# A transformer block's product-key experts: 256 gathered rows per token against a dense pass over all 16,384 experts

## The chip, the cores and the metric

The kernel runs on one core of one Trainium2 chip, in f32 throughout. The metric is the device time of one execution in microseconds, the median of several runs. Where the text speaks of a profile, one execution was recorded by the hardware profiler. TensorE (PE) does matrix products, VectorE (DVE) and ScalarE (ACT) work on elements and read PSUM, GpSimd (POOL) works on elements in SBUF and issues gathers, and SyncE (SP) issues the plain loads.

## The reference

256 tokens of width 1024 pass through three blocks: a mixer with pooling and convolution followed by the experts, a block of gated linear attention with a feed-forward layer, and a block of sparse attention with a feed-forward layer. The change concerns the experts of the first block:

```python
q = (hb @ w_q).reshape(PEER_TOKEN_BLOCK, PEER_HEADS, 2, PEER_HALF)          # 8 heads, 2 halves of 128
s = jnp.einsum('thpc,hpkc->thpk', q, sub_keys).astype(jnp.float32)          # 128 keys each
top_s, top_i = lax.top_k(s, PEER_TOPK)                                      # 16 of each half
cand_s = top_s[:, :, 0, :, None] + top_s[:, :, 1, None, :]                  # 256 sums
fin_s, fin_pos = lax.top_k(cand_s, PEER_TOPK)                               # 16 experts a head
idx = jnp.take_along_axis(cand_i, fin_pos, axis=-1)                         # key i * 128 + key j
gates = jax.nn.softmax(fin_s, axis=-1)
act = jax.nn.gelu(jnp.einsum('thkd,td->thk', expert_u[idx], hb))
return jnp.einsum('thk,thkd->td', gates * act, expert_v[idx])
```

Each token so uses 128 of the 16,384 experts; `expert_u` and `expert_v` hold a row of 1024 numbers for each.

## The kernel before, in words

The program is written engine by engine, each engine's list in the order in which the code stands, joined by semaphores. Activations lie transposed: 128 partitions of the width, 8 tiles (`KT`) of 256 tokens.

Weights flow through a ring in SBUF (`wring`, 4 slots). The table `STREAM` says in which order, `USED` when a slot is free. TensorE's small results go round four PSUM banks; `GROUPS` lists the groups in order and says whether ScalarE or VectorE empties each. `begin` waits until the bank's last group has been emptied, and `done` reports a full one. Four more banks (`wide`) hold longer sums.

The expert stage works on units: a unit is one head of one half of the tokens (128), 16 units in all. For a unit VectorE selects the 16 experts of each token in 13 steps (`select`: maxima, their places, the 256 sums, and again). GpSimd then issues 16 gathers (`gather`, L503), one for each rank: row `idx` of a table in which u and v of an expert stand side by side, 8 KB for each of 128 tokens, 1 MB a gather, into one of 8 buffers (`G`). For each rank VectorE multiplies u with the token's row and sums (`weigh`, L1388), ScalarE takes two such dots through Gelu and, when VectorE has multiplied in the gate, writes the weight on a diagonal (L663, `arena<-cst,arena`), and TensorE adds diagonal times v to a sum of 128 tokens x 1024 in two banks (L2110, two matmuls of 512 columns a rank). The queries and scores of later heads and the projections of the memory (`between`) stand between these on TensorE. The first half of the tokens is served first: its output projection, norm and queries are computed alone (L1931, L2063) before those of the second half. At the end sums are transposed back (`back`) and added to the residual, and the first groups of the next block (`gla_lr`, `mean_mix0`, `gla_qk0`) are computed by halves of the tokens.

In the feed-forward layers (`ffn`) the down projection sums over all 22 tiles in the wide banks; four matmuls with zeros (L2288) start these sums.

## Time and profile before

| | us |
|---|---|
| median of 3 runs | 1613.24 |
| lowest, highest | 1611.41, 1617.57 |
| span of the profiled execution | 1608.7 |
| TensorE busy in it | 1490.8 (93%) |
| VectorE busy | 944.0 (59%) |
| GpSimd busy | 597.0 (37%) |
| ScalarE busy | 412.9 (26%) |

The page gives no time of the profiled execution beside its span; the median of the runs is 4.5 us above the span. A matmul's busy time in the profile overlaps with its neighbour's, so rates are read from the start of one group to the start of the next.

### The profile page before, as it was taken

To read this page: it belongs to the slowest core of one execution; us is meant where nothing else is said; L and a number is where in the kernel's file an instruction comes from. 1 tells how busy PE (TensorE), PEld (TensorE's weight loads), DVE (VectorE), ACT (ScalarE), POOL (GpSimd) and SP (SyncE) were. 2 spreads that over 40 slices of the span, in tenths; PEclk is the share of its full clock that TensorE was granted. 3 is DMA by queue.
4 is the path that set the end of the run, shared out by engine and by line. 5 is a ranking of instruction groups with operands and counts; after the bars stand their busy time and mean duration, and the time that the engine had idled before them with its cause. 6 is when DMAs were issued, how large, how long until landed. Compare 5 with 4: busy or idle time off the path is not lost.

```text
span 1608.7 us, 22053 instructions
## 1 busy us (share of the span) xinstructions
PE 1490.8 (93%) x7680; PEld 1122.0 (70%) x7682; DVE 944.0 (59%) x2391; ACT 412.9 (26%) x1006; POOL 597.0 (37%) x525
## 2 busy tenths in 40 slices
PE   8999899989899877777799999999999999999997
PEld 7999845554445323223247788999998888899997
DVE  5652587666766776676457734555553145555554
ACT  2110223222222232222115521121123145311112
POOL 4860234334344444443333105555520000455551
PEclk9999999999999999999999999999999999999999
DMA  8464699999999999999994227444424220544431
GB/s 334 157 232 166 256 427 427 426 411 427 427 423 426 425 427 427 427 427 390 426 399 163 76 100 283 166 163 170 139 107 156 105 79 1 213 168 157 157 130 39
DMA packets 63383, 420.63 MB, mean 261 GB/s; under 512 B 7340, under 2 KB 7788, under 8 KB 16812
## 3 DMA queue, kind: packets, MB, share of 16 engines
q0 software_dynamic: 38560, 277.19, 41.5%
q1 hardware_dynamic: 24736, 142.35, 24.8%
q8 instruction: 47, 0.77, 0.2%
q14 instruction: 40, 0.33, 0.1%
HBM read 417.28 MB, written 3.45 MB: 262 GB/s over the span
## 4 chain that ended last, share of the span: by engine, by line
PE 66%; DMA 20%; issue 5%; DVE 4%; POOL 3%; ACT 2%; SPq 0%; POOLq 0%; DVEq 0%
DMA arena<-uv_dram,arena 18%; PE bank L2309 15%; PE wide L2349 9%; PE wide L2110 9%; PE bank L1841 6%; PE bank L1867 4%; PE bank L1960 2%; PE bank L1931 2%; POOL arena L503 2%; PE bank L2476 2%; PE bank L1921 2%; PE bank L2277 2%; PE bank L1818 2%; ACT arena L663 1%; PE bank L2132 1%
## 5 line engine op out<-in xcount | busy, mean ns | idle before, releaser
L2110 PE MATMUL wide<-arena 128*128 128x512 f32 x1024 | 473.0, 609 | 95.7 <-ACT arena L663 95.5
L2110 PEld LDWEIGHTS wide<-arena 128*128 128x128 f32 x1024 | 189.7, 193 | 356.5 <-issue 194.2
L1388 DVE CUSTOM_DVE_ANT_0 arena<-arena,wide 128x1024 f32<-128x1024 f32 x256 | 312.5, 1221 | 191.4 <-DMA arena<-uv_dram,arena 186.5
L503 POOL DMA_INDIRECT arena<-uv_dram,arena x256 | 259.4, 1013 | 405.3 <-PE wide L2110 287.8
L663 ACT ACTIVATE arena<-arena 128x2 f32<-128x2 f32 (+4 forms) x205 | 72.2, 354 | 532.8 <-DVE arena L1388 413.4
L1602 DVE SCALAR_TENSOR_TENSOR arena<-arena,prm 128x255 f32<-128x255 f32 (+1 forms) x152 | 126.0, 849 | 55.6 <-ACT arena L663 55.5
L2349 PE MATMUL wide<-arena,wring 128*128 128x256 f32 x704 | 158.6, 379 | 0.0
L2349 PEld LDWEIGHTS wide<-arena,wring 128*128 128x128 f32 x704 | 130.9, 190 | 16.2
L1636 DVE TENSOR_TENSOR arena<-bank,arena 128x128 f32<-128x128 f32 x266 | 73.9, 290 | 105.2 <-PE bank L2309 101.6
L514 POOL TENSOR_TENSOR arena<-arena 128x512 f32<-128x512 f32 x15 | 20.2, 1349 | 280.8 <-ACT arena L663 280.1
L663 ACT ACTIVATE arena<-bank 128x128 f32<-128x128 f32 (+8 forms) x101 | 40.4, 402 | 303.2 <-PE bank L2309 104.5
L2309 PE MATMUL bank<-arena 128*128 128x128 f32 x912 | 108.0, 275 | 0.0
L530 POOL TENSOR_TENSOR arena<-wring 128x512 f32<-128x512 f32 x38 | 48.3, 1272 | 158.0 <-PE bank L2309 153.7
L2309 PEld LDWEIGHTS bank<-arena 128*128 128x128 f32 x912 | 104.9, 192 | 0.0
L663 ACT ACTIVATE arena<-cst,arena 128x128 f32<-128x128 f32 x256 | 88.8, 394 | 41.2 <-DVE arena L1409 40.5
L1841 PE MATMUL bank<-hT,wring 128*128 128x256 f32 x384 | 84.9, 380 | 1.6 <-DVE hT L1149 1.6
L1841 PEld LDWEIGHTS bank<-hT,wring 128*128 128x128 f32 x384 | 72.3, 190 | 12.2 <-DVE hT L1149 2.4
L2309 PE MATMUL bank<-hT,wring 128*128 128x128 f32 x608 | 80.2, 275 | 0.0
L2309 PEld LDWEIGHTS bank<-hT,wring 128*128 128x128 f32 x608 | 76.9, 192 | 2.0
L663 ACT ACTIVATE arena<-arena,prm 128x256 f32<-128x256 f32 x76 | 41.5, 593 | 113.9 <-DVE arena L1636 113.9
L1818 PE MATMUL bank<-arena,wring 128*128 128x256 f32 x224 | 51.7, 391 | 7.7 <-DMA wring<-win_dram 7.7
L533 POOL TENSOR_TENSOR arena<-arena,wring 128x512 f32<-128x512 f32 x38 | 54.5, 1435 | 0.0
(288 smaller groups left out, 2118.0 us busy)
## 6 DMA issues: line engine op xcount, KB each, us to landing
wring<-ffn_dram SPq DMA_DIRECT2D x43, 1024.0 KB, 5.0
wring<-ffn_dram SPq DMA_DIRECT2D x44, 512.0 KB, 3.5
wring<-win_dram SPq DMA_DIRECT2D x15, 1024.0 KB, 5.3
wring<-wout_dram SPq DMA_DIRECT2D x12, 1024.0 KB, 4.8
wring<-wq_dram SPq DMA_DIRECT2D x5, 1024.0 KB, 7.6
wring<-mix_dram SPq DMA_DIRECT2D x4, 1024.0 KB, 5.3
arena<-uv_dram,arena POOLq DMA_INDIRECT x256, 12.0
wring<-memkv_dram SPq DMA_DIRECT2D x4, 1024.0 KB, 9.4
```

The costliest lines, as they stand in the source:

```text
L503: pool.indirect_dma_start(out=G[:, n % NBUF, :], out_offset=None, in_=a["uv"], in_offset=bass.IndirectOffsetOnAxis(ap=idx[:, u, r:r + 1], ...
L533: TT_(s2, s1, a11, ALU.subtract).then_inc(w_sums, 1)
L663: return nc.scalar.activation(o, i, func, scale=scale, **kw)
L1388: V.tensor_tensor_reduce(out=G[:, n % NBUF, 0:D], in0=G[:, n % NBUF, 0:D], in1=wide[:, 0:2, :].rearrange("p a b -> p (a b)"), scale=1.0, s ...
L1602: return V.scalar_tensor_tensor(out=fy[:, k % 2, c, sh:S], in0=src, scalar=w_, in1=fy[:, k % 2, c, sh:S], op0=ALU.mult, op1=ALU.add)
L1636: V.tensor_tensor(o, own, i, ALU.add).then_inc(joined, 1)
L1818: ins = MM(b[:, m * S:(m + 1) * S], w[:, (m * KT + k) * 128:(m * KT + k + 1) * 128], src[:, k, :], start=k == 0 and m == 0, stop=k == KT - ...
L1841: ins = MM(b[0:rows, m * S:(m + 1) * S], w[:, (m * kt + k) * width:(m * kt + k) * width + rows], src[:, k, :], start=k == 0, stop=k == kt - 1)
L1867: ins = MM(o, a_[:, q * 128:(q + 1) * 128], b_[:, q, :], start=q == 0, stop=q == 3)
L2110: ins = MM(wide[:, 2 + h, :], diag[:, n % 4, e, :], G[:, r % NBUF, D + 512 * h:D + 512 * (h + 1)], start=r % (HEADS * TOPK) == 0, stop=r % ...
L2309: ins = MM(o, a_[:, q * 128:(q + 1) * 128], b_[:, q, :], start=q == 0, stop=q == 3)
L2349: ins = MM(wide[:, m // 2, (m % 2) * S:(m % 2 + 1) * S], w[:, (16 + m) * 128:(17 + m) * 128], fh[:, k % 2, :], start=False, stop=last and ...
```

## The change

The gathers go. Every expert is computed for every token. `TILES` = 128 tiles of 128 experts (all i for one j: expert 128 i + j) are taken by twos, 64 duos. The U pass (`hidden_duo`) computes both tiles of a duo for all 256 tokens, 16 matmuls of 256 columns, and ScalarE writes Gelu of them into a table `wexp` of 256 x 16,384 numbers that fills the arena. The gates of a token form a 128 x 128 matrix: GpSimd makes a matrix with the gate where key i is the chosen one (`pick_i`, 128 ranks by 128 keys, one tensor_scalar for a token), ScalarE (tokens 0 to 127) or VectorE (128 to 255) one with a 1 where key j is (`pick_j`), and TensorE multiplies the two. Four tokens make a quad, which fills a wide bank; the picks of two quads (`HOLD`) stand ready at a time. `QUADS_AFTER` sets the places of the 64 quads among the duos: quads of the first half after duos 14 to 35, of the second after duos 38 to 62, at an even rate. After a quad VectorE multiplies its gates onto the duos that have been computed (`quad`), and ScalarE writes the gates of those to come into the table (`quad_rest`); a later duo is then multiplied onto these (`weigh`). The selections of a half must be complete before a turn (`turn_chosen`, after duos 12 and 36), which transposes the chosen keys and gates. The V pass (`value_rows`) then sums table times v for 128 tiles, 8 matmuls of 256 columns each, in the four wide banks.

Around it: the output projection, queries and scores are computed for both halves at once, the memory projections stand among them, the leading groups of the next block come after the V pass for all tokens, the pooling maps have a load of their own (`group_w`), and the zero matmuls of the feed-forward layers go (the first product starts the sum).

The diff, cut to its core:

```diff
-          ("memkv", 4, 2048), ("glalr", 1, 128), ("glaqk", 3, 2048), ("glamq", 1, 2048), ("glav", 2, 3072), ("glag", 3, 2048),
+STREAM = [("win", 16, 2048), ("mix", 4, 2048), ("wout", 4, 2048), ("memkv0", 2, 2048), ("wq", 7, 2048), ("memkv1", 2, 2048),
+          ("eu", DUOS, 2048), ("ev", DUOS, 2048),
...
+TURN_AT = (12, 36)
+QUADS_AFTER = [[] for _ in range(DUOS)]
+for _g in range(QUADS):
+    QUADS_AFTER[14 + _g * 21 // 31 if _g < QUADS // 2 else 38 + (_g - QUADS // 2) * 24 // 31].append(_g)
+TOKENS_AT = [4 * sum(len(_q) for _q in QUADS_AFTER[:_p]) for _p in range(DUOS)]
...
-                    pool.indirect_dma_start(out=G[:, n % NBUF, :], out_offset=None, in_=a["uv"],
-                                            in_offset=bass.IndirectOffsetOnAxis(ap=idx[:, u, r:r + 1], axis=0),
...
+            for t in range(S):
+                half, q = divmod(t, 128)
+                if q == 0:
+                    pool.wait_ge(freed[ACT_], TAKEN[GROUP0[f"turn{half}"]])
+                if t % 4 == 0 and t >= 4 * HOLD:
+                    pool.wait_ge(q_full, t // 4 - HOLD + 1)
+                nc.gpsimd.tensor_scalar(pick_i[:, t % (4 * HOLD), :], iota, turned_[half][:, 0, q:q + 1],
+                                        turned_[half][:, 2, q:q + 1], ALU.is_equal, ALU.mult).then_inc(pick_i_in, 1)
...
+            def gelus(p):
+
+                n = TOKENS_AT[p]
+                b = full(f"eu{p}").rearrange("p (j t) -> p j t", j=2)
+                if n == 0:
+                    copy(by_tile[:, 2 * p:2 * p + 2], b.rearrange("p j (a t) -> p j a t", a=TT), func=ACT.Gelu).then_inc(freed[ACT_], 1)
+                    return
+                for t in range(TT):
+                    m = min(max(n - 128 * t, 0), 128)
+                    if m < 128:
+                        copy(wexp[:, t, 2 * p:2 * p + 2, m:128], b[:, :, 128 * t + m:128 * t + 128], func=ACT.Gelu)
+                copy(b[:, :, 0:n], b[:, :, 0:n], func=ACT.Gelu).then_inc(e_gelu, 1)
...
+                copy(wexp[:, half, 2 * p + 2:TILES, q:q + 4], b[:, 2 * p + 2:TILES, :]).then_inc(q_kept, 1)
...
+            def picks_j(g):
+
+                if g >= HOLD:
+                    act.wait_ge(q_full, g - HOLD + 1)
+                o = 4 * (g % HOLD)
+                for e in range(4):
+                    steps(copy(pick_j[:, o + e, :], iota, func=ACT.Abs, bias=turned_[0][:, 1, 4 * g + e:4 * g + e + 1]))
+                steps.join()
+                copy(pick_j[:, o:o + 4, :], pick_j[:, o:o + 4, :], func=ACT.Relu, scale=-1.0, bias=1.0).then_inc(pick_j_in, 1)
...
+                for g in QUADS_AFTER[p]:
+                    quad_rest(g, p)
+                    if g + HOLD < QUADS // 2:
+                        picks_j(g + HOLD)
...
-                    V.tensor_tensor_reduce(out=G[:, n % NBUF, 0:D], in0=G[:, n % NBUF, 0:D],
...
+                V.tensor_tensor(pick_j[:, o:o + 4, :], iota.unsqueeze(1).broadcast_to([128, 4, 128]),
+                                turned_[1][:, 1, q:q + 4].unsqueeze(2).broadcast_to([128, 4, 128]), ALU.is_equal).then_inc(pick_j_in, 1)
...
+                dve.wait_ge(e_gelu, sum(TOKENS_AT[o] > 0 for o in range(p + 1)))
+                dve.wait_ge(q_done, n // 4)
+                for t in range(1 if n <= 128 else 2):
+                    m = min(n - 128 * t, 128)
+                    w = wexp[:, t, 2 * p:2 * p + 2, 0:m]
+                    ins = V.tensor_tensor(w, b[:, :, 128 * t:128 * t + m], w, ALU.mult)
+                ins.then_inc(freed[DVE_], 1)
...
+                dve.wait_ge(q_full, g + 1)
+                dve.wait_ge(q_kept, g + 1)
+                w = wexp[:, half, 0:2 * p + 2, q:q + 4]
+                V.tensor_tensor(w, wide[:, g % 4, :].rearrange("p (t j) -> p j t", t=4)[:, 0:2 * p + 2, :], w, ALU.mult).then_inc(q_done, 1)
...
+            for n in range(4):
+                dve.wait_ge(ev_sum, n + 1)
+                V.tensor_tensor(xT[:, 2 * n:2 * n + 2, :], wide[:, n, :].rearrange("p (a t) -> p a t", a=2),
+                                xT[:, 2 * n:2 * n + 2, :], ALU.add).then_inc(added, 1)
                 add_groups.n += 1
...
+                dve.wait_ge(added, add_groups.n)
+                for k in range(2 * n, 2 * n + 2):
+                    V.tensor_scalar(xgm[:, k, :], xT[:, k, :], fin[:, 2, k:k + 1], None, ALU.mult).then_inc(gained0, 1)
...
+            def hidden_duo(p):
+
+                w = slot("eu", p)
+                b = begin(f"eu{p}")
+                for e in range(2):
+                    for k in range(KT):
+                        ins = MM(b[:, e * S:(e + 1) * S], w[:, (e * KT + k) * 128:(e * KT + k + 1) * 128], hT[:, k, :],
+                                 start=k == 0, stop=k == KT - 1)
...
+                if g >= 4:
+                    pe.wait_ge(q_done, g - 3)
+                pe.wait_ge(pick_j_in, g + 1)
+                pe.wait_ge(pick_i_in, 4 * g + 4)
+                for e in range(4):
+                    o = 4 * (g % HOLD) + e
+                    ins = MM(wide[:, g % 4, 128 * e:128 * e + 128], pick_i[:, o, :], pick_j[:, o, :], start=True, stop=True)
+                ins.then_inc(q_full, 1)
+
+            for p in range(DUOS):
+                hidden_duo(p)
+                if p in TURN_AT:
+                    turn_chosen(TURN_AT.index(p))
+                for g in QUADS_AFTER[p]:
+                    quad(g)
+
+            def value_rows(j, m, w):
+
+                o = (j % 2) * D + m * 128
+                return MM(wide[:, m // 2, (m % 2) * S:(m % 2 + 1) * S].rearrange("p (a t) -> p a t", a=TT), w[:, o:o + 128],
+                          by_tile[:, j], start=j == 0 and m % 2 == 0, stop=j == TILES - 1 and m % 2 == 1)
...
+            pe.wait_ge(q_done, QUADS)
...
+                for j in (2 * p, 2 * p + 1):
+                    for m in range(KT):
+                        ins = value_rows(j, m, w)
+                ins.then_inc(ev_used, 1)
...
+            for q in range(4):
+                for j in range(TILES - 4, TILES):
+                    for m in (2 * q, 2 * q + 1):
...
-                            ins = MM(wide[:, 2 + h, :], diag[:, n % 4, e, :], G[:, r % NBUF, D + 512 * h:D + 512 * (h + 1)],
-                                     start=r % (HEADS * TOPK) == 0, stop=r % (HEADS * TOPK) == HEADS * TOPK - 1)
-                        ins.then_inc(v_used, 1)
...
+            lead("gla_lr", 1, 16, slot("glalr", 0))
...
+            lead("gla_qk0", 2, 128, slot("glaqk", 0))
...
-                for n in range(4):
-                    MM(wide[:, n, :], zero[:, 0:128], zero[:], start=True, stop=False)
```

How the change moves instructions. The lists count a program's instructions, which the trace shows as two records for an f32 matmul. TensorE in the expert stage, before (L2110: diagonals times v; L1960: half a query projection; L1952: scores; L1931: queries of one half of the tokens):

```order
L2110 MATMUL wide<-arena 128x512 x8
L1931 MATMUL bank<-hT,wring 128x128 x16
L2110 MATMUL wide<-arena 128x512 x4
L1952 MATMUL bank<-wring,arena 128x128 x4
L2110 MATMUL wide<-arena 128x512 x12
L1960 MATMUL bank<-hT,wring 128x256 x8
```

And now, from the last memory projection on (L1891) to the first quads (L1929: U tiles; L1938: the turn; L1949: quads):

```order
L1908 MATMUL bank<-wring,arena 128x128 x4
L1891 MATMUL bank<-wring,arena 128x256 x16
L1929 MATMUL bank<-hT,wring 128x256 x208
L1938 MATMUL bank<-cst,arena 128x128 x3
L1929 MATMUL bank<-hT,wring 128x256 x32
L1949 MATMUL wide<-wring 128x128 x8
L1929 MATMUL bank<-hT,wring 128x256 x16
L1949 MATMUL wide<-wring 128x128 x4
```

The projections stand ahead of the U tiles, where they stood between the gathered ranks.

TensorE at the end of the stage, before (L2036: transposes back; L2053 and L2044: leading groups of the next block; L2220: its first gate matmul):

```order
L2110 MATMUL wide<-arena 128x512 x12
L2036 MATMUL wide<-cst,arena 128x128 x8
L2053 MATMUL bank<-arena,wring 16x128 x8
L2044 MATMUL bank<-arena,cst 128x128 x8
L2053 MATMUL bank<-arena,wring 128x128 x16
L2220 MATMUL bank<-arena,prm 96x256 x4
```

And now (L1962: the V pass; L1989 and L1997: the leading groups; L2096: the gate matmul):

```order
L1949 MATMUL wide<-wring 128x128 x4
L1929 MATMUL bank<-hT,wring 128x256 x16
L1962 MATMUL wide<-arena,wring 128x256 x1024
L1989 MATMUL bank<-arena,wring 16x256 x8
L1997 MATMUL bank<-arena,cst 128x256 x8
L1989 MATMUL bank<-arena,wring 128x256 x16
L2096 MATMUL bank<-arena,prm 96x256 x4
```

The transposes back are gone, and the leading groups have all tokens' columns behind the last matmul of the V pass.

GpSimd in the stage, before:

```order
L607 TENSOR_TENSOR arena<-arena 128x2x128 x3
L503 DMA arena<-uv_dram,arena 128x2048 x256
L617 TENSOR_TENSOR arena<-xT 128x8x128
L620 TENSOR_TENSOR arena<-arena 128x2x128 x3
L617 TENSOR_TENSOR arena<-xT 128x8x128
L620 TENSOR_TENSOR arena<-arena 128x2x128 x3
L626 DMA arena<-reset_dram 96x2048
```

And now:

```order
L500 TENSOR_TENSOR arena<-arena 128x512 x3
L598 TENSOR_SCALAR wring<-wring 128x128 x256
L603 TENSOR_TENSOR arena<-xT 128x512 x4
L607 TENSOR_TENSOR arena<-arena 128x512 x3
L609 DMA arena<-reset_dram 96x2048
```

256 gathers give way to 256 picks, one for a token.

## Rows read from the trace of the kernel before

**Rows 1.** The page, the span in 40 equal slices: TensorE, its clock, and bytes moved.
```profile
PE   8999899989899877777799999999999999999997
PEclk9999999999999999999999999999999999999999
GB/s 334 157 232 166 256 427 427 426 411 427 427 423 426 425 427 427 427 427 390 426 399 163 76 100 283 166 163 170 139 107 156 105 79 1 213 168 157 157 130 39
```

**Rows 2.** Busy time: stretch, length, engines (instructions), TensorE clock, DMA share, GB/s.
```profile
148.60:855.33 706.73, 609.18 (x2007) 322.71 (x2005) 470.02 (x1296) 188.25 (x506) 269.70 (x267) 0.99 0.96 401
```

**Rows 3.** The waits of 190 to 845 us: who for whom, total, times, longest.
```profile
POOL arena L503 <- PE wide L2110: 287.8, 106, 7.7
...
DVE arena L1388 <- DMA arena<-uv_dram,arena: 186.5, 236, 3.7
...
PE wide L2110 <- ACT arena L663: 95.5, 75, 5.0
```

**Rows 4.** Timeline of TensorE: start, duration, line, operation, records; idle time ahead.
```profile
148.82 14.45 PE L1931 MATMUL bank<-arena,wring 128*128 128x128 f32 x128
163.11 2.84 PE L2063 MATMUL bank<-arena,wring 128*128 128x128 f32 x24
...
187.11 1.04 PE L1942 MATMUL wide<-cst,hT 128*128 128x128 f32 x8
187.98 3.74 PE L1931 MATMUL bank<-hT,wring 128*128 128x128 f32 x32
...
219.70 3.62 PE L1960 MATMUL bank<-hT,arena 128*128 128x256 f32 x16
223.16 7.03 PE L2110 MATMUL wide<-arena 128*128 128x512 f32 x16
...
855.33 1.96 PE L2220 MATMUL bank<-arena,prm 16*96 16x256 f32 x8
...
858.19 13.98 PE L1841 MATMUL bank<-hT,wring 128*128 128x256 f32 x64
872.00 5.32 PE L2132 MATMUL bank<-wring,hT 128*128 128x384 f32 x16
```

**Rows 5.** The page, DMA issues: count, KB each, median us to landing.
```profile
wring<-ffn_dram SPq DMA_DIRECT2D x43, 1024.0 KB, 5.0
```

**Rows 6.** Busy time while the first weights load, 10 to 20 us.
```profile
10.00:20.00 10.00, 10.00 (x44) 8.66 (x43) 4.29 (x6) 0.51 (x2) 2.18 (x2) 1.00 1.03 427
```

**Rows 7.** GpSimd by line and form: count, busy us, mean ns, idle before.
```profile
L530 POOL TENSOR_TENSOR arena<-wring 128x512 f32<-128x512 f32 x38 | 48.3, 1272 | 158.0 <-PE bank L2309 153.7 <-DMA wring<-ffn_dram 4.3
...
L635 POOL TENSOR_TENSOR arena<-arena 96x1024 f32<-96x1024 f32 x8 | 17.2, 2156 | 26.7 <-DVE arena L1502 17.3 <-DVE arena L1482 9.4
...
L620 POOL TENSOR_TENSOR arena<-arena 128x256 f32<-128x256 f32 x6 | 4.4, 728 | 0.5
```

**Rows 8.** ScalarE by line and form.
```profile
L663 ACT ACTIVATE arena<-cst,arena 128x128 f32<-128x128 f32 x256 | 88.8, 394 | 41.2 <-DVE arena L1409 40.5 <-DVE arena L1406 0.5 <-PE wide L2110 0.2
...
L663 ACT ACT_TABLE_LOAD x29 | 37.2, 1283 | 5.8 <-DVE arena L1701 5.3
...
L663 ACT ACTIVATE arena<-arena 128x512 f32<-128x512 f32 x12 | 7.2, 622 | 12.3 <-DMA arena<-invcnt_dram 7.4 <-DVE arena L1239 4.9
```

**Rows 9.** Timeline of VectorE, first and last instruction of one head's selection.
```profile
170.08 0.49 DVE L1328 MAX8 arena<-arena 128x8 f32<-128x128 f32 x2 [0.74 <-ACT arena L663]
...
179.70 0.17 DVE L1378 SCALAR_TENSOR_TENSOR arena<-arena 128x16 uint32<-128x16 f32 x1 [0.15 <-DVE arena L1374]
```

**Rows 10.** VectorE by line and form: an add of 512 columns from PSUM.
```profile
L1269 DVE TENSOR_TENSOR xT<-bank,xT 128x512 f32<-128x512 f32 x8 | 5.5, 687 | 26.4 <-PE bank L2277 18.9 <-PE bank L2476 7.5
```

**Rows 11.** TensorE by line and form: the zero matmuls.
```profile
L2288 PE MATMUL wide<-zero 128*128 128x512 bf16 x6 | 1.6, 379 | 0.1
```

**Rows 12.** Busy time of a sparse and a dense stretch, columns as in rows 2.
```profile
320.00:330.00 10.00, 5.04 (x10) 1.93 (x9) 6.31 (x23) 0.90 (x3) 2.76 (x3) 0.80 1.02 429
...
1000.00:1200.00 200.00, 200.00 (x1442) 190.30 (x1441) 111.10 (x247) 39.03 (x85) 98.35 (x76) 1.00 0.46 159
```

More of the change, by code:

```diff
@@ L1313, in join @@
[L1313 to L1321 removed]
+            add_groups("wout", xg0, P("g_ffn", 0, 8))
+            inverse("mean_ffn")
+            V.tensor_tensor(qTa[:, 0:2, :], halves(full("wqa")), rstd[:].unsqueeze(1).broadcast_to([128, 2, S]), ALU.mult)\
+                .then_inc(freed[DVE_], 1)
@@ L1450, in _ @@
[L1450 to L1462 removed]
+                        ins = V.tensor_reduce(chosen[:, t, p, 16 * h:16 * h + 16], oh[:, 16 * p:16 * p + 16], X, ALU.add)
@@ new lines, in turn_chosen, with quad @@
+            def turn_chosen(half):
+                b = begin(f"turn{half}")
+                pe.wait_ge(chosen_ready, half + 1)
+                for q in range(3):
+                    ins = nc.tensor.transpose(b[:, 128 * q:128 * q + 128], chosen[:, half, q, :], ident)
+                done(ins)
+            def quad(g):
+                if g >= 4:
[6 more added lines that the diff above has]
+                ins.then_inc(q_full, 1)
@@ new lines, in _, with lead @@
+            for q in range(4):
+                for j in range(TILES - 4, TILES):
+                    for m in (2 * q, 2 * q + 1):
+                        ins = value_rows(j, m, last[j // 2 - DUOS + 2])
+                ins.then_inc(ev_sum, 1)
+            def lead(stage, tiles, rows, w):
+                b = begin(stage)
+                for m in range(tiles):
+                    for k in range(KT):
+                        if m == 0:
+                            pe.wait_ge(gained0, k + 1)
+                        ins = MM(b[0:rows, m * S:(m + 1) * S], w[:, (m * KT + k) * rows:(m * KT + k + 1) * rows], xgm[:, k, :],
+                                 start=k == 0, stop=k == KT - 1)
+                done(ins)
```

775 lines of the change are left out of this document (278 added, 497 removed).

## The prediction, made before the result was known

> **What bounds the kernel now.** I read the page first, then the expert stage by itself. The page's lines in 40 slices show the DMA engines full at 421 to 427 GB/s from about 200 to 760 us, while TensorE's share falls to seven tenths [rows 1]. The stage from the first output-projection matmul of the mixer (148.82 us) to the first gate matmul of the next block (855.33 us) lasts 706.5 us, and in it 401 GB/s are moved [rows 2, 4]. The list of waits says the same: VectorE waits 186.5 us for gathered rows, GpSimd waits 287.8 us for a buffer, and TensorE waits 95.5 us behind ScalarE's diagonals [rows 3]. So the expert stage is bound by 256 gathers of 1 MB each; TensorE has air in it, and the queries and memory projections are hidden in that air. Outside the stage TensorE is the bound (busy throughout in 1000 to 1200, [rows 12]), and there the change touches nearly nothing.
>
> **How long a matmul instruction takes.** This carries the whole sum. A program's f32 matmul stands in the trace as two records: the half projection has 8 instructions in the order and 16 records in the trace, 3.46 us from its start to the next group's [rows 4]. From the long runs [rows 4]: 64 records of 256 columns fill 858.19 to 872.00, so 13.81 / 32 = 0.4316 us an instruction; 128 records of 128 columns fill 148.82 to 163.11, so 14.29 / 64 = 0.2233 us. Transposes have one record each, 8 in 0.87 us [rows 4].
>
> **The sum.** Of the stage's old work nothing stays as it was: gathers, dots, diagonals, their 512 value instructions, and the transposes of h and of the output go. What TensorE has to do from the same starting point to the same end is now one serial list, in instructions of 256 columns:
> - output projection 64, first queries 16, mean 2, memory 64, queries 112: 258, which is 111.3 us;
> - U pass, 64 pairs of tiles by 16: 1024, which is 442.0 us;
> - V pass, 128 tiles by 8: 1024, which is 442.0 us;
> - the three leading groups of the next block, 8 + 8 + 16 = 32: 13.8 us.
>
> To these come 32 score matmuls and 256 gate matmuls of 128 columns, 288 x 0.2233 = 64.3 us (57.2 of it gates), and 6 transposes, 0.7 us. Together 1074.1 us against 706.5, so +367.6 us. All of it lies on TensorE, one behind the other, and so on the path. The DMA side of it is light: each pair of tiles is 1 MB (2048 f32 columns) per 16 instructions, 6.9 us; one such load lands in 5.0 us, 427 GB/s were reached in a stretch fed by the SP queue, and the ring has four slots [rows 5, 6]. 1 MB per 6.9 us is 152 GB/s. What the gather's end frees, the bandwidth, is used by nobody.
>
> **What must keep up with TensorE, so that the sum holds.** Between duos 14 and 35 there are 32 quads in 22 duos, so a duo has 6.91 + 32/22 x 0.89 = 8.2 us; between 38 and 62, 32 in 25 and 8.05 us; the worst case is two quads after one duo, 8.7 us.
> - GpSimd makes four 128x128 tensor_scalars a quad; no row shows one. From both sides: its tensor_tensor of 128x256 takes 0.728 us and of 96x1024 2.16 us [rows 7], and less than nothing cannot be, since it only adds. By the nearest row I take at most 0.73. From behind duo 14 to behind duo 35 TensorE has 21 x 6.91 + 32 x 0.89 = 173.6 us, in which GpSimd makes the picks of 30 quads (two stand ready): it may take 173.6 / 120 = 1.45 us before TensorE waits. With the near row it is hidden, cost 0; with the 128x512 row, 1.27 us, as well.
> - ScalarE in the first half: Gelu in three pieces at 0.4 each, and a quad's four 128x128 activates (0.35 apart by 88.8 / 256), one of 128x512 at 0.62, and the copy of the rest at some 0.5, between these two [rows 8]. That is 1.2 + 1.45 x 2.7 = 5.1 us a duo: hidden. The picks for the next quads are built after the last ones, before the next Gelu, and with 6.6 us in the worst case ScalarE is back in time.
> - VectorE: one head's selection takes 170.08 to 179.87, 9.8 us [rows 9]. The first half's eight heads, 78 us, start behind scores_0 at about 192 and must end before the first turn, which TensorE reaches at 148.8 + 111.3 + 7.1 + 13 x 6.91 = 357 us. The second half's eight heads come three steps per quad, some 2.5 us, with 0.3 to 0.5 for the quad's product and 0.4 for the pair's, in proportion to 0.687 us for 512 columns [rows 10]: 0.4 + 1.45 x 3 = 4.8 us a duo. Behind picks in the second half (0.7) it is less.
> - The waits that the change adds on TensorE: chosen_ready at both turns. The second is the close one: after quad 31 VectorE ends the gates through an Exp with a table load (1.28 us [rows 8]), a chain of some 6.5 us, and duo 36 gives 6.9. Cost 0 to 1. Behind a turn that waits stand all later U tiles. q_done = 64 before the V pass has duo 63 as its cover (6.9 us against 2).
> - End of the V pass: its last quarter frees 2 of 8 row blocks; the add (0.69 us, [rows 10]) and two gains of half that width are covered by the first six k of the leading matmul, 2.6 us. GpSimd's last square and three adds there are serial, 4 x 1.3 us [rows 7], and needed 13.8 us later. In the two feed-forward layers eight zeroing matmuls go, six of them seen, 1.6 us [rows 11]; this I set against 1.6 us for the small waits together.
>
> **The time.** Profiled span 1608.7 + 367.6 = 1976.3 us. The median of the runs is 1613.24, 4.5 us above the span (launch and end lie around it), so 1980.8: I predict 1981 us, slower by 23%. Its own range is 1974 (no waits, the zeroing matmuls saved, and 0.430 an instruction) to 1992 (10 us of small waits).
>
> **Rivals.**
> 1. *GpSimd is the bound.* If its tensor_scalar takes not 0.7 but 2.16 us (the largest row), the picks of 30 quads take 120 x 2.16 = 259 us per half, where TensorE has 173.6 and (24 duos, 32 quads) 194.3: +85 and +65, 2131 us. It begins at 1.45 us. For it: nothing shows this operation, and it has two per-row scalars. Against: one streamed input and a quarter of the columns of the 1.27 us row. 5%.
> 2. *Strided copies are the bound.* VectorE and ScalarE read the quad's bank, and write the big table, with a step of 128 elements; the rows have operands side by side at 0.62 and 0.69 us for 512 [rows 8, 10]. Hidden until the step costs about eight times as much: then ScalarE has 1.2 + 1.45 x (2.2 + 2.8) = 8.5 us a duo and adds some 5 us; at twelve times ScalarE adds 50 and VectorE in the second half another 45, about 2075 us. 5%.
> 3. *The clock falls.* In the gather stage the granted clock was 0.80 in a stretch in which TensorE was busy half of the time; in the dense stretch 1000 to 1200 it was 1.00 [rows 12]. The new stage has no such gaps unless rival 1 or 2 makes them. A tenth of the U pass at the 1.2 GHz level would add 44 us, 2025 us. 3%.
> 4. *The other side: an instruction is one record's time.* If the two records of an f32 matmul were one pass seen twice, or if the new forms issued at the record rate of 0.2158 us, the list would halve to 537 us and the kernel would be faster, 1613.2 - 169.5 = 1444 us. It decides at 706.5 / 2488 = 0.284 us an instruction (128-column ones counted half). The loads would then need 304 GB/s, which the queue has shown. Against: 3.46 us for 8 instructions cannot be read another way. 2%.
> 5. *Work outside the stage gets shorter or the same number by accident*, so that nothing is measurable: 1%.
>
> The Trainium skill, "TensorE: Matmul & The Clock Gate", section "Back-to-back issue gap", gives a warm gap of N / 2.4 + 2.5 ns, 109 ns for 256 columns; by it alone TensorE's list would be some 270 us, the 134 MB of tables would take 314 us at the queue's 427 GB/s, and rival 4 would be right in its sign. The row says 0.4316, four times as much; the skill's "FP8 and Floating Point Precision", section "TensorE Precision Notes", has true FP32 as four passes, and with that the row agrees.
>
> The Trainium skill, "SBUF — State Buffer", section "Door 1: The DMA port swizzle", speaks for rival 2: each access that crosses to a new 16-byte line pays a penalty, and in PSUM the line is two f32. It gives no number, and no row of before has such a step.
>
> **Chances.** The forecast 84%, the rivals 5, 5, 3, 2 and 1. The range runs from 1972 to 2020, since waits can only add and the unknown rates of GpSimd and of the strided operands reach upward; what is left out, over 2020 mostly, is about 14%. Within 0.5% (8 us, what a measurement of this kernel tells from no change) 1%, faster 2%, slower 97%.
>
> **What would show it.** Right: a U pass of about 499 us with the gates in it and a V pass of 442 us, TensorE at 98% or more and at clock 1.00 in both, about 155 GB/s in the V pass, no waits of TensorE for GpSimd, ScalarE or VectorE over 5 us in all, and records of 0.216 us. GpSimd's TENSOR_SCALAR of 128x128 well under 1.45 us. Wrong: TensorE waiting for a GpSimd row in the first half (rival 1), for q_done or for pick_j (rival 2), clock under 1.00 in a dense stretch (rival 3), a V pass of 221 us (rival 4).

## The result, and the profile after

| | us |
|---|---|
| median of 4 runs, after | 1979.48 (1978.80 to 1980.27) |
| median of 4 runs, before, same chip | 1615.4 (1611.41 to 1619.97) |
| ratio | 1.225, 95% interval 1.2216 to 1.2284 |
| span of the profiled execution, after | 1978.3 (its time 1980.15) |

Predicted were 1981 us and a span of 1976.3. (The title's 256 rows per token are 256 gathers for the whole stage; with two halves of the tokens that is 128 rows for each token.) The page after, busy time and instructions of each engine, then the share of TensorE, its clock, and what was moved, in 40 slices:

```profile
PE 1956.7 (99%) x10928; PEld 1751.4 (89%) x10928; DVE 695.2 (35%) x1842; ACT 374.1 (19%) x910; POOL 557.5 (28%) x524
...
PE   8999999999999999999999999999999999999998
...
PEclk9999999999999999999999999999999999999999
...
GB/s 301 162 197 128 141 140 157 139 128 128 128 140 136 129 128 142 156 149 149 149 153 157 158 149 151 89 107 261 163 164 152 109 141 114 1 181 160 159 159 43
```

Where [rows 1] had a plateau at 427 GB/s with TensorE at seven tenths, there is now a TensorE without a gap and DMA engines at a third of that. TensorE's timeline after, at the stage's start, at the first turn and the first quads, and at the seams of the passes (L1868 output projection, L1929 U tiles, L1938 turn, L1949 gates of a quad, L1962 V pass, L1989 and L1997 leading groups, L2096 the next block's first gate matmul):

```profile
148.84 27.79 PE L1868 MATMUL bank<-arena,wring 128*128 128x256 f32 x128
...
267.36 12.90 PE L1929 MATMUL bank<-hT,wring 128*128 128x256 f32 x59
...
357.15 0.49 PE L1938 MATMUL bank<-cst,arena 128*128 128x128 f32 x3
357.47 13.98 PE L1929 MATMUL bank<-hT,wring 128*128 128x256 f32 x64
371.29 1.95 PE L1949 MATMUL wide<-wring 128*128 128x128 f32 x16
...
551.82 0.49 PE L1938 MATMUL bank<-cst,arena 128*128 128x128 f32 x3
...
767.22 32.97 PE L1962 MATMUL wide<-arena,wring 128*128 128x256 f32 x152
...
1209.34 3.19 PE L1989 MATMUL bank<-arena,wring 128*16 128x256 f32 x14
1212.80 0.60 PE L1989 MATMUL bank<-arena,wring 128*16 128x256 f32 x2 [0.27 <-DVE arena L1399]
...
1223.89 1.96 PE L2096 MATMUL bank<-arena,prm 16*96 16x256 f32 x8
```

From start to start: the stage 148.84 to 1223.89 is 1075.05 us (706.51 before), the U pass with its gates 767.22 - 267.36 = 499.9, the V pass 442.1. The only idle time in the stage is 0.27 us. The rest of the kernel is 754.4 us long in this execution, 753.4 before. The windows of the V pass and of the rest (columns as in [rows 2]):

```profile
767.22:1209.34 442.12, 442.12 (x2050) 388.93 (x2048) 7.22 (x11) 4.59 (x8) 3.29 (x3) 1.00 0.42 148
...
1223.89:1978.30 754.41, 742.74 (x4723) 670.87 (x4722) 391.88 (x926) 202.42 (x455) 248.37 (x192) 1.00 0.40 136
```

So all of the time came from one place: the list of TensorE's instructions in the expert stage, at clock 1.00. What is left for the runs: is a float32 instruction really several passes; are the gates on the path; how far are GpSimd and the loads from being the bound; what is the even rate of the quads worth; and was the stage before indeed bound by the gathers.

### The profile page after: what moved, and what is told of

It is laid out like the page before. It is cut to its first block, busy times and chain, and to the rows that moved or that the text cites. A ratio compares the mean times of both kernels' runs of the same rounds, so it can differ in the third digit from the quotient of the medians.

```text
span 1978.3 us, 27415 instructions
## 1 busy us (share of the span) xinstructions
PE 1956.7 (99%) x10928; PEld 1751.4 (89%) x10928; DVE 695.2 (35%) x1842; ACT 374.1 (19%) x910; POOL 557.5 (28%) x524
## 4 chain that ended last, share of the span: by engine, by line
PE 96%; DVE 1%; DMA 1%; POOL 1%; SPq 0%; issue 0%; ACT 0%; DVEq 0%; POOLq 0%
PE bank L1929 22%; PE wide L1962 22%; PE bank L2183 12%; PE bank L1778 8%; PE wide L2223 8%; PE bank L1804 4%; PE wide L1949 3%; PE bank L2350 1%; PE bank L1859 1%; PE bank L2153 1%; PE bank L1868 1%; PE bank L1755 1%; PE bank L2008 1%; PE wide L2296 1%; DMA arena<-invcnt_dram 1%; PE wide L2329 1%
## 5 line engine op out<-in xcount | busy, mean ns | idle before, releaser
L1929 PE MATMUL bank<-hT,wring 128*128 128x256 f32 x2048 | 450.3, 379 | 0.0
L1962 PE MATMUL wide<-arena,wring 128*128 128x256 f32 x2048 | 442.2, 379 | 0.0
L1962 PEld LDWEIGHTS wide<-arena,wring 128*128 128x128 f32 x2048 | 389.1, 190 | 52.9
L1929 PEld LDWEIGHTS bank<-hT,wring 128*128 128x128 f32 x2048 | 385.4, 190 | 50.4
L598 POOL TENSOR_SCALAR wring<-wring 128x128 f32<-128x128 f32 x256 | 217.3, 862 | 351.5 <-ACT wring L646 199.0
L646 ACT ACTIVATE arena<-bank 128x512 f32<-128x512 f32 (+19 forms) x188 | 68.2, 379 | 675.7 <-PE bank L1929 349.0
L2223 PE MATMUL wide<-arena,wring 128*128 128x256 f32 x704 | 158.6, 379 | 0.0
L2223 PEld LDWEIGHTS wide<-arena,wring 128*128 128x128 f32 x704 | 130.9, 190 | 16.2
L1778 PE MATMUL bank<-hT,wring 128*128 128x256 f32 x608 | 135.6, 382 | 2.8 <-DVE hT L1110 2.8
L603 POOL TENSOR_TENSOR arena<-xT 128x512 f32<-128x512 f32 x4 | 4.3, 1082 | 458.7 <-DVE xT L1394 458.7
L1778 PEld LDWEIGHTS bank<-hT,wring 128*128 128x128 f32 x608 | 115.5, 192 | 19.3 <-DVE hT L1110 3.6
L1341 DVE TENSOR_TENSOR arena<-bank,arena 128x256 f32<-128x256 f32 (+11 forms) x74 | 23.3, 344 | 254.3 <-ACT bank L646 167.9
L2183 PEld LDWEIGHTS bank<-hT,wring 128*128 128x128 f32 x608 | 76.9, 192 | 2.0
```

The costliest lines, as they stand in the source:

```text
L598: nc.gpsimd.tensor_scalar(pick_i[:, t % (4 * HOLD), :], iota, turned_[half][:, 0, q:q + 1], turned_[half][:, 2, q:q + 1], ALU.is_equal, AL ...
L646: return nc.scalar.activation(o, i, func, scale=scale, **kw)
L1778: ins = MM(b[0:rows, m * S:(m + 1) * S], w[:, (m * kt + k) * width:(m * kt + k) * width + rows], src[:, k, :], start=k == 0, stop=k == kt - 1)
L1929: ins = MM(b[:, e * S:(e + 1) * S], w[:, (e * KT + k) * 128:(e * KT + k + 1) * 128], hT[:, k, :], start=k == 0, stop=k == KT - 1)
L1962: return MM(wide[:, m // 2, (m % 2) * S:(m % 2 + 1) * S].rearrange("p (a t) -> p a t", a=TT), w[:, o:o + 128], by_tile[:, j], start=j == 0 ...
L2183: ins = MM(o, a_[:, q * 128:(q + 1) * 128], b_[:, q, :], start=q == 0, stop=q == 3)
```

## The experiments

Each run stands beside runs of the kernel before on its chip (medians 1611.6 to 1612.0 us); "after" is the 1979.48 us above. Spans are compared with the span of 1978.3. The kernel before had a median of 1615.4 us beside "after", some 3.5 us more than beside these runs, so a difference of medians to "after" is good to about that.

### Every one-hot row twice (e1_pick2)

```diff
-                nc.gpsimd.tensor_scalar(pick_i[...], iota, ...).then_inc(pick_i_in, 1)
+                for again in range(2):
+                    if again:
+                        pool.wait_ge(picked, t + 1)
+                    ins = nc.gpsimd.tensor_scalar(pick_i[...], iota, ...)
+                    ins.then_inc(pick_i_in if again else picked, 1)
```

> Every one-hot row of GpSimd (the TENSOR_SCALAR of L598) is computed twice in a row, so a quad costs GpSimd eight instructions. In the profile after one takes 0.79 us at the median, 0.86 us at the mean (other waits in it included). My theory: TensorE needs two duos and their share of quads in about 15.5 us, that is 5.3 quads per 30 us; eight instructions are 6.3 to 6.9 us for a quad, so 31 quads of the first half take 196 to 214 us where TensorE passes the duos 15 to 38 in about 180 us, and the 32 quads of the second half take 200 to 220 us where TensorE has 215 us. Time 15 to 35 us longer, that is 1995 to 2015 us, waits before the gate matmuls that name POOL in the first half, few in the second. Rival 1 of the prediction (the threshold of 1.45 us per row is too high, GpSimd is already close to the bound at 0.79 us): each row more costs on the path, 64 quads x 4 x 0.79 us = 202 us, so 2180 us. A third: GpSimd has room twice over and nothing changes, within 3 us.

Measured: 2038.59 us (2036.72 to 2040.04), ratio to before 1.263 (1.2596 to 1.2664), so 59 us more than after, and above the 1995 to 2015 that I had expected. GpSimd's line, after and in this run (count, busy us, mean ns, idle ahead), and TensorE's waits in this run:

```profile
L598 POOL TENSOR_SCALAR wring<-wring 128x128 f32<-128x128 f32 x256 | 217.3, 862 | 351.5 <-ACT wring L646 199.0 <-PE wide L1949 152.5
```

```profile
L602 POOL TENSOR_SCALAR wring<-wring 128x128 f32<-128x128 f32 x512 | 415.2, 820 | 219.0 <-ACT wring L651 193.1 <-PE wide L1954 0.5
```

```profile
PE wide L1954 <- POOL wring L602: 36.0, 16, 4.3
```

The waits are 36 us. A quad's rows now take 8 x 0.82 = 6.6 us; for 30 quads that is 197 us where TensorE has 173.6 in the first half and about 194 in the second, so some 26 us by averages, 23 of them in the first half. By the timeline the nine waits of the first half are 24 us and the seven of the second 12: the averages fit the first half and miss most of the second. The other 20 us of the 57 in the span are not waits: TensorE's busy time rose from 1956.7 to 1976.6 with the same instructions. The timeline shows where (gates L1954, U tiles L1934):

```profile
454.90 1.13 PE L1954 MATMUL wide<-wring 128*128 128x128 f32 x8 [1.79 <-POOL wring L602]
455.87 7.07 PE L1934 MATMUL bank<-hT,wring 128*128 128x256 f32 x32
...
475.84 1.89 PE L1954 MATMUL wide<-wring 128*128 128x128 f32 x8 [4.21 <-POOL wring L602]
477.53 8.02 PE L1934 MATMUL bank<-hT,wring 128*128 128x256 f32 x32
```

Behind the wait of 4.21 us the same eight records take 1.89 us, where without a wait they take 1.05, and the next 32 take 8.02 instead of 7.07: the granted clock fell (its mean was 0.93 from 450 to 500 us, 1.00 in the kernel after). Behind the wait of 1.79 us it did not. The price of a wait can be more than the wait; my expectation had left this out. Rival 1 at its steep form (2180 us) is out; GpSimd's limit lies between 0.86 us a row, which brings no wait, and 1.64, which does; the 1.45 us that the prediction worked out lies between them and was not itself tried.

### Quads in threes (e2_bunch)

```diff
-    QUADS_AFTER[14 + _g * 21 // 31 if _g < QUADS // 2 else 38 + (_g - QUADS // 2) * 24 // 31].append(_g)
+    QUADS_AFTER[14 + 2 * (_g // 3) if _g < QUADS // 2 else 38 + 2 * ((_g - QUADS // 2) // 3)].append(_g)
```

> The same 64 quads, but in threes after every second duo instead of at an even rate of about 1.4 (first half) and 1.3 (second half) per duo. All instructions are the same; only the order changes. My theory: the ring of one-hot rows holds a few quads; within a bunch the later quads wait for GpSimd's four rows of 0.79 us each (3.2 us per quad, against 1.0 us of gate matmuls for a quad), so the third quad of each bunch, where the ring is empty, waits some 2.4 us: about 20 bunches x 2.4 = 48 us, 2027 us, between 2000 and 2045. Rival: the ring and the four places of wide cover a bunch of three, the waits are under 0.5 us each, time within 5 us of 1979.

Measured: 2079.93 us (2071.5 to 2080.69), ratio 1.2875 (1.2835 to 1.2915): 100 us more than after, and above the 2000 to 2045 that I had expected. The waits came where expected, 20 of them, and were 59 us instead of 48:

```profile
PE wide L1949 <- POOL wring L598: 53.9, 18, 3.5
...
PE wide L1949 <- DVE arena L1354: 4.9, 2, 2.5
```

I had left out the clock. TensorE's busy time rose by 1995.8 - 1956.7 = 39 us at an equal list; 59 + 39 = 98 of the 99 us in the span. Two windows of this run, one in the U pass and one in the V pass:

```profile
500.00:550.00 50.00, 44.40 (x203) 38.88 (x203) 18.90 (x74) 18.77 (x56) 25.74 (x32) 0.86 0.24 85
...
1000.00:1200.00 200.00, 200.00 (x929) 176.05 (x928) 0.00 (x0) 0.00 (x0) 0.00 (x0) 1.00 0.43 152
```

With a ninth of the time idle, in two waits of 3.1 and 2.5 us, the granted clock was 0.86, in the dense V pass 1.00; the two levels behind such means are 1.2 and 2.4 GHz. So against threes the even rate is worth 100 us of this kernel, 39 of them by the clock.

### Gate matmuls in 16 bits (e3_gates_upper)

```diff
+            def H(x):
+                return x.bitcast(bf16)[..., 1::2]
...
-                    ins = MM(wide[...], pick_i[:, o, :], pick_j[:, o, :], start=True, stop=True)
+                    ins = MM(wide[...], H(pick_i[:, o, :]), H(pick_j[:, o, :]), start=True, stop=True)
```

> The gate matmuls alone read the upper 16 bits of both float32 operands as bfloat16 (every second 16-bit element), so the weights of the gates are cut to 8 bits of mantissa; everything else is the same. This prices the 256 gate matmuls and asks if they lie on the path of TensorE. My theory: they cost 0.2233 us each in float32, and in bfloat16, if a float32 matmul is four passes, a quarter, 0.056 us: 256 x 0.167 = 43 us less, 1936 us. If weight loading, or a fixed cost of each instruction, binds at 128 columns: 0.11 us each, 29 us less, 1950 us. Rival: the gates hide beside something (the transfers, GpSimd), then the time stays at 1979.

Measured: 1943.97 us (1938.7 to 1947.3), ratio 1.2042 (1.2004 to 1.2079): 35.5 us less than after by the medians, 41.4 by the spans (1936.9). The gates lie on the path, and the rival that they hide is out. Of the two prices that I had named the timeline decides. Here eight gates, then the U tiles behind them:

```profile
371.44 0.62 PE L1952 MATMUL wide<-wring 128*128 128x128 bf16 x8
371.91 7.12 PE L1932 MATMUL bank<-hT,wring 128*128 128x256 f32 x32
```

Eight take 0.47 us from start to start, 0.059 each, against 0.2233 in float32: the quarter (0.056), not 0.11. 256 x (0.2233 - 0.059) = 42 us, and the spans differ by 41.4. The medians differ by less because the four executions lay from 1938.7 to 1947.3, with mean granted clocks of 0.999 down to 0.995. One instruction is now one record:

```profile
L1952 PE MATMUL wide<-wring 128*128 128x128 bf16 x256 | 22.3, 219 | 0.0
```

### Half of the V pass (e4_v_half)

```diff
-                for j in (2 * p, 2 * p + 1):
+                for j in (2 * p,):
```

> In the V pass the first 62 duos take only their even tile; all loads stay. Left out: half of the experts' contribution. TensorE needs 8 x 0.4316 = 3.45 us for a duo, and a duo still needs 1 MB: 304 GB/s. My theory (transfers have room, the matmul count alone sets the V pass): 62 x 8 x 0.4316 = 214 us less, 1765 us, V pass 228 us at TensorE without waits. Rival (the transfers set a floor somewhere above 3.45 us): V pass longer than 228 us with waits on wring from the queue of loads; at 1 MB in 2.62 us, the rate of the kernel before (401 GB/s), they would not show; at 5 us per MB the V pass is 310 us and the time 1847.

Measured, one run: 1766.99 us, span 1765.2, 213 us less than after where 214 were expected, and no wait of TensorE in the V pass. The first 223 us of it:

```profile
767.00:990.00 223.00, 223.00 (x1035) 196.31 (x1034) 3.58 (x7) 2.81 (x5) 1.20 (x1) 1.00 0.82 292
```

At twice the demand the loads still keep up, so the V pass is bound by its count of instructions: the 496 that were left out were worth 213 us, 0.43 each.

### V pass, U pass, and all three in 16 bits (e5_v_upper, e6_u_upper, e7_all_upper)

```diff
-                return MM(wide[...].rearrange("p (a t) -> p a t", a=TT), w[:, o:o + 128], by_tile[:, j], ...)
+                return MM(wide[...].rearrange("p (a t) -> p a t", a=TT)[:, ::-1], H(w[:, o:o + 128]), H(by_tile[:, j, ::-1]), ...)
...
-                        ins = MM(b[...], w[:, (e * KT + k) * 128:(e * KT + k + 1) * 128], hT[:, k, :], ...)
+                        ins = MM(b[...], H(w[:, (e * KT + k) * 128:(e * KT + k + 1) * 128]), H(hT[:, k, :]), ...)
```

> The 1024 matmuls of the V pass alone read the upper 16 bits of both float32 operands as bfloat16 (every second 16-bit element; the two halves of the tokens in the other order, same columns), so v and the weighted activations are cut to 8 bits of mantissa. Loads and all else are the same. My theory: a float32 matmul of 256 columns is 0.4316 us because it is four passes of 0.108 us; one pass makes a duo 16 x 0.108 = 1.73 us, less than the 2.62 us that 1 MB took in the kernel before, so the V pass becomes bound by the loads: 64 x 2.62 = 168 us instead of 442, time 1979 - 274 = 1705 us, TensorE about 65 % busy there, waits naming the loads, near 400 GB/s. Rival 4 of the prediction (one record's time, 0.216 us, per instruction): 1024 x 0.216 = 221 us for the pass, 1758 us, no waits. A third: reading every second element, or weight loading, holds a matmul at 0.43 us: no change.

> The 1024 matmuls of the U pass alone read the upper 16 bits of both float32 operands as bfloat16, so u and the normed tokens are cut to 8 bits of mantissa there. All else is the same, the gate matmuls in float32. My theory: 0.108 us each, a duo 1.7 us instead of 6.9; then the loads bind the first 15 duos (2.62 us each, about 40 us instead of 104), and GpSimd's rows bind the rest: 64 quads x 4 x 0.79 = 202 us, with the start of each half some 215 us instead of 396. U pass about 260 us instead of 500, time 1740 us, TensorE waiting for POOL before the gate matmuls. Here each microsecond of GpSimd is on the path, which is rival 1 of the prediction come true. If ScalarE is the bound instead (5.1 us a duo in the first half), the first half takes 118 us and the second 105, time 1755. If the matmuls take 0.216 us: 3.45 us a duo and 1 us a quad, 5 us a duo, hidden partly behind GpSimd: 1770. The run with quads in threes showed that waits also lower the clock granted to TensorE (TensorE's busy time rose by 39 us at 59 us of waits); that would come on top.

> U, V and gate matmuls all read the upper 16 bits of their float32 operands as bfloat16. My theory: lists 118 us as now, 15 duos bound by loads 40 us, the quads bound by GpSimd 215 us, V pass 168 us by the loads: the stage 541 us instead of 1075, time 1979 - 534 = 1445 us, which is 170 us under the kernel before: the dense stage without gathers would win once a matmul is one pass. Rival: U and V both bound by loads together (128 MB at 401 GB/s = 335 us) and GpSimd hidden: the stage is 453 us and the time 1357. Rival on the other side: no gain of one pass over four; then the time stays near 1979.

| run | median us | ratio to before (95%) | expected |
|---|---|---|---|
| V in 16 bits | 1706.6 | 1.0588 (1.0533 to 1.0643) | 1705 |
| U in 16 bits | 1738.13 | 1.0793 (1.0745 to 1.0841) | 1740 |
| U, V, gates in 16 bits | 1467.79 | 0.9114 (0.9076 to 0.9152) | 1445 |

The V pass in 16 bits: four duos from the ring, then one duo per load, then the window over most of the pass:

```profile
767.20 7.42 PE L1965 MATMUL wide<-arena,wring 128*128 128x256 bf16 x64
776.11 1.99 PE L1965 MATMUL wide<-arena,wring 128*128 128x256 bf16 x16 [1.49 <-DMA wring<-ev_dram]
778.59 1.99 PE L1965 MATMUL wide<-arena,wring 128*128 128x256 bf16 x16 [0.50 <-DMA wring<-ev_dram]
```

```profile
780.00:930.00 150.00, 116.89 (x932) 85.97 (x930) 3.43 (x5) 1.65 (x4) 1.90 (x2) 0.99 0.98 406
```

64 instructions of 256 columns take 7.42 us, 0.116 each, against 0.4316 in float32: a factor of 3.7 (3.8 for the gates). By the Trainium skill, "FP8 and Floating Point Precision", section "TensorE Precision Notes", true FP32 is four passes; the trace agrees but for a few per cent. A duo now takes 2.48 us from start to start, and that is its 1 MB load. The pass lasted 767.20 to 930.35, 163 us (168 expected): rival 4's mechanism, one pass per instruction, exists, but not in float32, and behind it the loads are the bound.

The U pass in 16 bits lasted 259.9 us (260 expected). TensorE's waits, and the window of the second half:

```profile
PE wide L1952 <- POOL wring L598: 40.1, 33, 2.4
...
PE bank L1932 <- DMA wring<-eu_dram: 6.1, 8, 2.1
PE wide L1952 <- ACT wring L646: 5.9, 4, 2.4
```

```profile
410.00:527.00 117.00, 93.44 (x689) 78.56 (x690) 53.72 (x116) 27.09 (x88) 112.57 (x128) 0.88 0.64 240
```

GpSimd is busy 112.6 of 117 us: now it is the bound, as rival 1 said, but beside a TensorE nearly four times as fast and not with a row that is three times as slow. That is why the gates in 16 bits brought nothing more: with all three parts the U pass is 526.05 - 267.55 = 258.5 us again, and TensorE waits longer for GpSimd:

```profile
PE wide L1952 <- POOL wring L598: 72.5, 42, 3.5
```

The 1445 us were too low by a slip of mine: the two passes took 259 + 161 us, as expected (255 + 168), but my 541 us for the stage left out the leading groups, 14.6 us in the kernel after. With them the sum is 1460, and the profiled execution took 1460.25; the other three took 1466 to 1473.

### The kernel before, its weighting in 16 bits (e8_before_upper)

```diff
-                            ins = MM(wide[:, 2 + h, :], diag[...], G[...], ...)
+                            ins = MM(wide[:, 2 + h, :], H(diag[...]), H(G[...]), ...)
```

> The kernel before, with its 1024 weighting matmuls of the gathered expert rows (L2110 there, the only large group of the stage: 473 us busy in 706) reading the upper 16 bits of both float32 operands, as the U and V passes do in the dense version. It asks whether the first term of the prediction (the stage before is bound by its 256 gathers of 1 MB at 401 GB/s, not by TensorE) holds, and whether the comparison of the dense stage in 16 bits with the kernel before is a fair one. My theory: TensorE's busy time falls by some 300 us and the time stays, 1612 us within 5. Rival: half of the stage's time was TensorE's in turns with the gathers; then it is 20 us or more faster. Another: less work on TensorE lowers its granted clock (it was 0.80 in a stretch of the stage) and the pieces after the stage are slower, up to 5 us.

Measured: 1613.19 us against 1611.66, ratio 1.0003 (0.9977 to 1.0029), 10 and 13 runs. The stage and TensorE's wait in it:

```profile
148.82:855.33 706.51, 379.79 (x1498) 213.17 (x1497) 472.04 (x1297) 187.53 (x506) 269.52 (x267) 0.67 0.96 401
```

```profile
PE wide L2113 <- ACT arena L663: 325.2, 111, 6.0
```

```profile
POOL arena L503 <- PE wide L2113: 344.2, 124, 5.5
```

TensorE's busy time fell by 229 us (609.2 in [rows 2]; some 300 expected; the 1024 matmuls of the expectation are the records of 512 instructions), its wait behind the diagonals rose from 95.5 us [rows 3] to 325.2, and the stage ends at the same microsecond at the same 401 GB/s. The gathers bound the stage; the granted clock fell to 0.67 there and cost nothing. GpSimd's wait for a buffer that TensorE frees, 287.8 us in [rows 3], rose to 344.2 though TensorE was done sooner: a long wait that names an engine does not show that this engine is the bound.

### Two of four rows to VectorE (e9_share)

On top of the version with U, V and gates in 16 bits, for tokens 128 to 255:

```diff
+                if half and t % 4 >= 2:
+                    continue
                 nc.gpsimd.tensor_scalar(pick_i[...], iota, ...)
...
+                for e in (2, 3):
+                    V.tensor_scalar(pick_i[:, o + e, :], iota, turned_[1][:, 0, q + e:q + e + 1],
+                                    turned_[1][:, 2, q + e:q + e + 1], ALU.is_equal, ALU.mult).then_inc(pick_v_in, 1)
```

> As the run with U, V and gates in 16 bits, but in the second half of the tokens VectorE makes two of the four one-hot rows of each quad, with one TENSOR_SCALAR each. There the second half (31 quads, 420 to 525 us) is bound by GpSimd at 3.3 us a quad. My theory: GpSimd then needs 1.6 us a quad, VectorE about 0.7 + 2 x 0.25 + 0.5 = 1.7 us, and the loads (26 MB at 400 GB/s) 68 us: the second half takes about 75 us instead of 105, 1438 us against 1468. Rival: GpSimd's rows slow down while VectorE works on the same memory (0.79 us becomes 1.1 or more), or VectorE's own chain binds: no gain, 1460 to 1475.

Measured: 1424.63 us (1417.99 to 1427.3), ratio 0.8815 (0.8767 to 0.8862). The second half, without and with the share:

```profile
411.00:526.00 115.00, 77.43 (x563) 58.06 (x562) 54.04 (x115) 25.66 (x88) 111.66 (x128) 0.79 0.66 241
```

```profile
411.00:477.00 66.00, 56.01 (x535) 45.69 (x533) 64.51 (x175) 23.15 (x83) 63.29 (x64) 1.00 0.98 387
```

From the second turn to the V pass it is 70.6 us instead of 115.3, 45 us less (30 expected). The slots for loads now come free early enough, and the DMA engines are full; TensorE's clock is back at 1.00. GpSimd's rows in the same two stretches, without and with the share:

```profile
L598 POOL TENSOR_SCALAR wring<-wring 128x128 f32<-128x128 f32 x128 | 111.7, 888 | 5.0 <-ACT wring L646 5.0
```

```profile
L601 POOL TENSOR_SCALAR wring<-wring 128x128 f32<-128x128 f32 x64 | 63.4, 1005 | 5.5 <-ACT wring L649 5.0 <-PE wide L1960 0.4
```

A row took 1.005 us instead of 0.888, 13% more, and on VectorE 0.354 us where I had taken 0.25. So the rival (both slow each other down) is true in part; its 1.1 us a row was nearly reached, but half as many rows outweigh it. GpSimd and VectorE are now busy for 63.3 and 64.5 of 66 us.

With u, v and gates cut to 8 bits of mantissa this dense version is 12% faster than the kernel before; in float32 its list on TensorE alone, 1074 us, is longer than the old stage of 706.5, wherever the quads are placed. Both kernels still load float32 tables. Tables stored in 16 bits would halve the bytes of both; VectorE is busy for 470 us of the stage before [rows 2], so by an estimate from this row that kernel could fall by up to some 235 us, to about 1380, which is less than 1425. No run shows this, and so it stays open which of the two would win with such tables.

## Why the prediction was right, step by step

- *The bound before.* Right: with 229 us less of TensorE's work the stage did not move (e8).
- *The price of an instruction.* Right: 0.4316 us gave 442.0 for each pass, 442.1 was measured; half a pass gave 213 us of 214 (e4).
- *The sum.* 1074.1 us predicted, 1075.05 measured. The gates, 57.2 us in it, are on the path (e3).
- *What keeps up: GpSimd.* The step was right, a term in it was too small. I took at most 0.73 us for a row, by its nearest row in count of columns; it took 0.79 us at the median and 0.86 at the mean. The threshold of 1.45 us, worked out from TensorE's side, is what decided, and the runs bracket it: no wait at 0.86, 36 us of waits at 1.64 (e1). By the same averages the second half would begin to wait at 1.62, and at 1.64 it waited 12 us where the averages give 3, so they alone set the limit too high there.
- *ScalarE and VectorE, strided operands (rival 2).* Hidden, as said. ScalarE was busy 23.9 of the 50 us from 450 to 500, 3.9 us a duo where I had 5.1. But I had misread the operands: only the quad's bank is read with a step of 128 elements; the table is read and written in runs of four adjacent numbers, one for each token of the quad, with 128 elements from run to run. (My sum for the rival was off as well: its 2.8 us for the copy are 5.6 times 0.5, not eight times.) The quad's product on VectorE and the copy of the rest on ScalarE:

```profile
L1354 DVE TENSOR_TENSOR arena<-wide,arena 128x472 f32<-128x472 f32 x2 | 1.3, 638 | 0.0
```

```profile
L646 ACT ACTIVATE arena<-wide 128x392 f32<-128x392 f32 x2 | 1.0, 488 | 0.3 <-PE wide L1949 0.3
```

  An add with operands side by side took 0.687 us for 512 [rows 10] and an ACTIVATE 0.622 [rows 8]. That is 1.35 against 1.34 ns an element on VectorE and 1.24 against 1.21 on ScalarE: the step of 128 in PSUM cost next to nothing. The Trainium skill, "SBUF — State Buffer", section "Door 1: The DMA port swizzle", has a penalty for each access that crosses to a new 16-byte line. The table's runs of four float32 are 16 bytes each, so this trace does not test the rule in SBUF.
- *The turns.* No wait at either in float32; in the faster versions, where the cover is gone, 2.0 us for both together.
- *The end of the stage and the zero matmuls.* I set 1.6 us that six seen zero matmuls cost against 1.6 us for small waits. The one wait at the end of the stage was 0.3 us, yet the rest of the kernel became 1.0 us longer. The timelines of the rest, side by side, show what happened. Two groups of L1841 before, and the same groups, L1778, after:

```profile
999.11 7.17 PE L1841 MATMUL bank<-hT,wring 128*128 128x256 f32 x32 [0.85 <-DVE hT L1149]
...
1272.08 7.15 PE L1841 MATMUL bank<-hT,wring 128*128 128x256 f32 x32
```

```profile
1367.38 7.17 PE L1778 MATMUL bank<-hT,wring 128*128 128x256 f32 x32 [1.42 <-DVE hT L1110]
...
1640.65 8.52 PE L1778 MATMUL bank<-hT,wring 128*128 128x256 f32 x32
```

  Without the zero matmuls 1.7 us are saved, 0.85 at each of two layers. Two waits for VectorE's normed tokens grow by 1.2 us together (0.85 and 0.73 before, 1.42 and 1.36 after). And at 1640 us TensorE, never idle, ran for 8.6 us at a granted clock of 0.84, which took 1.7 us more than the same instructions before; it came behind narrow matmuls of 90 and 30 columns, which in the kernel before were followed by 1.00. Why the clock fell this time stays open. Two of the four executions after had a mean clock of 0.999 instead of 0.998 and a span of 1977.0.
- *From the span to the median.* Here luck helped. The span was 2.0 us above the forecast of 1976.3, but I had added 4.5 us, the distance of the old median from one span. The profiled execution after took 1.85 us more than its span, and the median lies 1.2 above that span. The two misses cancel in part, and 1981 lies 1.5 us from the median.
- *The clock (rival 3).* Right that it stays at 1.00 without gaps. (The 8.6 us at 0.84 in the last block are the exception, outside the stage.) What would bring it I had not priced: in e1 and e2 waits were followed by stretches at the lower level, 20 us on top of 36, and 39 on top of 59. In e1 this was so behind each of its ten waits of 2.00 to 4.30 us, and behind none of the six of 0.50 to 1.79.
- *The other side (rival 4).* Wrong for float32, as judged, and the condition under which it turns true was found: at one pass (0.116 us) TensorE needs little over a quarter of its time, loads and GpSimd bind, and the sign changes (0.911, and 0.882 with the rows shared).

## What to carry to other kernels

A dense pass replaces a gather when its whole list of matmuls is shorter than the gathers took (here at 0.284 us an instruction, as the prediction worked out), and its loads and helper engines keep up. Count the passes of the data type first (0.43 against 0.116 us for 256 columns), since that one factor decided the sign; below 0.155 us (2.48 us of loading for every 16) the loads are the bound. Ask for each helper engine at which duration it would start to hold the bound back, not only how long it takes: that threshold stays useful when the duration was guessed. Spread short foreign work evenly into a dense run on TensorE; waits of a few microseconds cost up to two thirds more than themselves through the clock (39 us on top of 59).

## What the runs showed of the hardware

- Reading float32 data in place as 16-bit values with a step of two elements, for the stationary and the moving operand, and with a negative step over the token halves, ran at 0.116 us for 256 columns; no copy or cast was needed.
- The clock of TensorE was 0.86 in the stretch of e2 with a ninth idle, in two waits of 3.1 and 2.5 us, and 0.67 in the stage of e8 with 46% idle; in dense stretches of the same runs it was 1.00. The share of idle time does not tell the clock by itself: in the V pass of e5, from 780 to 930 us, 22% was idle, mostly in waits of 0.5 us, and the clock was 0.99.
- It can fall without idle time: 0.84 for 8.6 us in the last block of the kernel after.
- GpSimd's row of 128 columns with two per-row scalars took 0.82 us back to back; VectorE's took 0.354. With VectorE making rows at the same time GpSimd's took 1.005 us instead of 0.888 (e9 against e7, second half).
- A step of 128 float32 in a PSUM bank cost VectorE and ScalarE next to nothing (0.638 us for 472 elements, 0.488 for 392).
- A steady stream of 1 MB loads reached 406 GB/s over 150 us, one each 2.48 us (422 GB/s) in its middle, nearly as fast as the gathers before (427).
